# Opening of a two-block transformer kernel: slot order, partial sums, the sum of squares and the place of the x-pair pieces

**Profiler page.** How to read it: one execution, slowest core, us unless ns; L and a number is a source line. 1 busy time by engine, 2 the same in 40 slices (tenths; PEclk the granted TensorE clock), 3 DMA queues, 4 the chain that set the end, 5 groups by cost and what they waited for, 6 DMA issues and landing times.

```text
span 2378.9 us, 28735 instructions
## 1 busy us (share of the span) xinstructions
PE 2356.1 (99%) x11212; PEld 1965.1 (83%) x11212; DVE 1463.5 (62%) x1994; ACT 1141.3 (48%) x1474; POOL 87.2 (4%) x121
## 2 busy tenths in 40 slices
PE   9999999999999999999999999999999999999999
PEld 5678898988889988888888888888788788888777
DVE  7887765554446455776756675666765555455674
ACT  4344455544445454443444445554545555455453
POOL 0000100000000000000000100000100000000010
PEclk9999999999999999999999999999999999999999
DMA  9976543555554457887655555455665555545565
GB/s 397 402 294 208 185 144 121 174 174 186 189 169 140 142 173 257 290 291 245 218 190 190 179 177 167 157 163 185 228 210 188 167 178 168 182 163 176 187 220 177
DMA packets 131242, 478.98 MB, mean 201 GB/s; under 512 B 15282, under 2 KB 15538, under 8 KB 125986
## 3 DMA queue, kind: packets, MB, share of 16 engines
q1 hardware_dynamic: 126080, 458.41, 57.6%
q0 software_dynamic: 3728, 17.76, 2.1%
q10 hardware_dynamic: 1298, 0.97, 0.1%
HBM read 470.80 MB, written 6.29 MB: 201 GB/s over the span
## 4 chain that ended last, share of the span: by engine, by line
PE 90%; DVE 5%; ACT 2%; DMA 1%; issue 1%; DVEq 0%; ACTq 0%
PE G L843 25%; PE G L845 25%; PE G L844 25%; PE A L854 4%; DVE wlo L1474 2%; PE A L843 1%; PE A L845 1%; PE A L844 1%; PE A L925 1%; PE A L905 1%; PE G L839 1%; DMA ada<-in_weights 1%; DVE ada L1488 1%; ACT whi L1130 1%; PE A L998 1%
## 5 line engine op out<-in xcount | busy, mean ns | idle before, releaser
L1474 DVE TENSOR_TENSOR wlo<-raw,whi 128x1024 fp32r<-128x1024 f32 (+2 forms) x778 | 919.7, 1186 | 699.4 <-ACT whi L1130 697.3
L1130 ACT ACTIVATE whi<-raw 128x1024 fp32r<-128x1024 f32 (+2 forms) x778 | 796.8, 1025 | 825.2 <-PE G L845 747.9
L843 PE MATMUL G<-whi,XH 128*128 128x512 f32 (+3 forms) x2804 | 1083.0, 386 | 8.3 <-DVE wlo L1474 6.0
L845 PE MATMUL G<-whi,XL 128*128 128x512 f32 (+3 forms) x2804 | 1067.1, 381 | 0.0
L844 PE MATMUL G<-wlo,XH 128*128 128x512 f32 (+3 forms) x2804 | 1066.3, 380 | 0.0
L843 PEld LDWEIGHTS G<-whi,XH 128*128 128x128 f32 x2804 | 527.1, 188 | 105.3 <-DVE wlo L1474 11.8
L845 PEld LDWEIGHTS G<-whi,XL 128*128 128x128 f32 x2804 | 526.6, 188 | 94.6
L844 PEld LDWEIGHTS G<-wlo,XH 128*128 128x128 f32 x2804 | 527.3, 188 | 90.6 <-issue 0.5
L1488 DVE CUSTOM_DVE_ANT_0 ada<-ada,dil 128x2048 f32<-128x2048 f32 x32 | 75.0, 2347 | 3.3 <-DMA ada<-in_weights 3.2
L843 PE MATMUL A<-whi,XH 128*128 128x512 f32 x180 | 73.4, 408 | 1.5 <-DVE wlo L1474 1.5
L845 PE MATMUL A<-whi,XL 128*128 128x512 f32 x180 | 70.1, 389 | 0.0
(11 more groups left out here) (232 smaller groups left out, 1573.0 us busy)
## 6 DMA issues: line engine op xcount, KB each, us to landing
raw<-in_weights SPq DMA_DIRECT2D x724, 512.0 KB, 3.7
ada<-in_weights SPq DMA_DIRECT2D x32, 1024.0 KB, 11.1
raw<-in_weights SPq DMA_DIRECT2D x80, 384.0 KB, 3.1
raw<-in_weights SPq DMA_DIRECT2D x16, 288.0 KB, 3.0
spill<-nat POOLq DMA_DIRECT2D x8, 512.0 KB, 5.2
CP<-spill POOLq DMA_DIRECT2D x8, 512.0 KB, 6.3
raw<-in_weights SPq DMA_DIRECT2D x8, 336.0 KB, 3.1
FT<-in_xT SPq DMA_DIRECT2D x4, 512.0 KB, 5.7
```

The costliest lines, as they stand in the source:

```text
L843: pe.matmul(acc, xh[:, k, half], wh, start=(k == start), stop=False)
L845: ins = pe.matmul(acc, xl[:, k, half], wh, start=False, stop=(k == end - 1))
L1130: ac.activation(whi[r % NSPL][:, 0:2 * cols], raw[o.home[n]][:, 0:2 * cols], ACT.Copy).then_inc(hi_done, 1)
L1474: ve.tensor_tensor(wlo[r % NSPL][:, 0:2 * cols], raw[o.home[n]][:, 0:2 * cols], whi[r % NSPL][:, 0:2 * cols].bitcast(F32), ALU.subtract).t ...
```

**Starting point.**

- median of 3 runs: 2380.54 us (2380.19 to 2381.92)
- profiled execution: time, span: 2380.19 us, 2378.9 us
- TensorE (PE) busy: 2356.1 us, 99%
- VectorE (DVE) busy: 1463.5 us, 62%
- ScalarE (ACT) busy: 1141.3 us, 48%
- mean granted clock of TensorE: 0.999
- HBM traffic, mean rate: 478.98 MB, 201 GB/s; 397 and 402 GB/s in the first two fortieths of the span
- ada blocks on VectorE (L1488): 32, mean 2347 ns

**Reference program.**

```python
def first_block(x, c, positions, w_ada, b_ada, g_pre, g_post, w_in, ...):
        mod = jnp.einsum('bd,de->be', jax.nn.silu(c), w_ada[layer]) + b_ada[layer]
        shift, scale, gate = jnp.split(mod, 3, axis=-1)
        h = rms_norm(x, g_pre[layer]) * (1.0 + scale[:, None, :]) + shift[:, None, :]
        proj = jnp.einsum('bsd,de->bse', h, w_in[layer])
        ...
```

**Patch.**

`OPEN_SLOTS` has another order, in which groups 6 to 10 take k = 0 and k = 2 one right after the other; these groups sum in the runs (0, 4), (4, 8), (8, 12), groups 2 to 5 as before. `WHOLE` holds other slots: 16 of the first 66 where it had 14. The ada blocks behind slot 15 stand at other places (`due`). The pieces open.1 to open.7 leave `AFTER` and stand right behind the take of the ada block that ends their pair. VectorE adds all squares down to one tile, TensorE sums it with one matmul instead of eight, and twelve dummy matmuls into P[2] go. The squares stand ahead of the silu of c on ScalarE. In the head, VectorE normalizes tile 0 ahead of `take(1)`, and `take(1)` stands behind the reciprocal. ScalarE no longer waits on `normed`.

```diff
--- before.py
+++ after.py
@@ -67,13 +67,14 @@
 RESIDENT = (0, 1)
 PARTIAL = (9, 2, 3, 4, 5, GATE0, 6, 7, 8)
 OPENING = 4
-OPEN_SLOTS = (*((n, 0) for n in STARTED), (0, 2), (1, 2), (2, 2), (3, 2),
-              *((n, k) for k in (4, 6) for n in (2, 3, 0, 1)),
-              *((n, k) for n in (4, 5, 6, 7, 8, 9, GATE0) for k in (2, 4, 6)),
+OPEN_SLOTS = ((2, 0), (0, 0), (3, 0), (1, 0), (4, 0), (5, 0), (6, 0), (7, 0), (6, 2), (7, 2), (8, 0), (8, 2), (9, 0),
+              (9, 2), (GATE0, 0), (GATE0, 2),
+              (0, 2), (1, 2), (2, 2), (3, 2), (2, 4), (2, 6), (3, 4), (3, 6), (0, 4), (0, 6), (4, 2), (4, 4), (4, 6),
+              (1, 4), (1, 6), (5, 2), (5, 4), (5, 6), *((n, k) for n in (6, 7, 8, 9, GATE0) for k in (4, 6)),
               *((n, k) for n in STARTED for k in (8, 10)))
-SEGMENTS = {n: ((0, 2), (2, 8), (8, 12)) for n in PARTIAL}
+SEGMENTS = {n: ((0, 2), (2, 8), (8, 12)) if n in (2, 3, 4, 5) else ((0, 4), (4, 8), (8, 12)) for n in PARTIAL}
 SPARED = (3, 4, 6)
-WHOLE = frozenset([*range(OPENING), 6, 9, 12, 15, 18, 21, 27, 33, 39, 45])
+WHOLE = frozenset([*range(OPENING), 5, 8, 11, 14, 17, *range(24, 66, 6)])
 SOURCES = {"w_in": ("w_in", 0), "w_ada": ("w_ada", 0), "w_kv_b": ("w_kv_b", 0), "w_mla": ("w_mla_proj", 0),
            "w_dil": ("w_dil_proj", 0), "w_o": ("w_o", 0), "w_a": ("w_in_a_2", 0), "w_oa": ("w_out_a_2", 0),
            "w_qb": ("w_q_b_2", 0), "w_kvb": ("w_kv_b_2", None), "w_ob": ("w_out_b_2", 0),
@@ -115,7 +116,7 @@
     scale, shift = zip(*(modulation(j) for j in range(KT)))
     plan += [scale[0], shift[0], slots[0], slots[1], scale[1], slots[2], shift[1], slots[3]]
     later = [x for j in range(2, KT) for x in (scale[j], shift[j])]
-    due = [*range(4, 16), *range(18, 34, 2), *range(35, 67, 4)]
+    due = [*range(4, 8), *range(8, 16), *range(17, 41, 3), *range(42, 66, 3)]
     for n, slot in enumerate(slots[OPENING:], OPENING):
         plan.append(slot)
         plan += [x for x, at in zip(later, due) if at == n]
@@ -222,8 +223,7 @@
 }
 
 AFTER = {
-    9: "open.1 rst.1", 13: "open.2", 17: "open.3", 20: "rst.2", 22: "late.0", 24: "rot.0", 30: "rst.3", 40: "open.4",
-    42: "open.5", 46: "open.6", 48: "rot.1", 50: "rot.2", 52: "rot.3", 54: "rot.4", 64: "open.7",
+    9: "rst.1", 13: "rst.2", 22: "late.0", 24: "rot.0", 30: "rst.3", 48: "rot.1", 50: "rot.2", 52: "rot.3", 54: "rot.4",
     66: "p1.0", 304: "p2.0", 345: "r1.0", 346: "r1.1", 347: "r1.2", 348: "r1.3",
     352: "r1.4", 353: "r1.5", 354: "r1.6", 355: "r1.7", 384: "p2.1", 432: "rms.0 np0.0 np0.1",
     433: "nx0.0 nx0.1 np0.2", 531: "r2.0", 532: "r2.1", 538: "r2.2", 539: "r2.3", 540: "r2.4", 541: "r2.5",
@@ -478,6 +478,8 @@
             while n < len(self.plan) and self.slot_of.get(n, s) <= s:
                 if self.slot_of.get(n) not in self.whole:
                     self.walk.append(("take", n, 0))
+                if self.plan[n][0] == "ada" and self.plan[n][2] < 2048 and self.plan[n][2] // 128 % 2:
+                    self.walk.append(("piece", "open", self.plan[n][2] // 256))
                 n += 1
             return n
 
@@ -644,8 +646,8 @@
     moved = [sem(f"moved_G{n}") for n in range(4)] + [sem(f"moved_A{n}") for n in range(4)]
     hi_done, lo_done, modulated, gated = (sem(n) for n in ("hi_done", "lo_done", "modulated", "gated"))
     x_hi, x_lo, side_hi, rows_made, rows_gp = (sem(n) for n in ("x_hi", "x_lo", "side_hi", "rows_made", "rows_gp"))
-    squared, sq_added, rst_root, normed, h_ready = (
-        sem(n) for n in ("squared", "sq_added", "rst_root", "normed", "h_ready"))
+    squared, sq_added, rst_root, h_ready = (
+        sem(n) for n in ("squared", "sq_added", "rst_root", "h_ready"))
     csil_done, ang_done, ang_abs, ang_cos, tables = (sem(n) for n in ("csil_done", "ang_done", "ang_abs", "ang_cos", "tables"))
     ones_set, kz_set, kzi_set = sem("ones_set"), sem("kz_set"), sem("kzi_set")
     cos_done, roped, doubled, negmaxed, exped, silued, mv_copied = (
@@ -1076,13 +1078,8 @@
                 pe.wait_ge(ident_landed, 16)
 
         first_rows()
-        for n in range(2):
-            pe.wait_ge(sq_added, n + 1)
-            for k in range(4):
-                ins = pe.matmul(P[3][:, 0:T], ones[:, :], sqx[:, 8 * n + k, :], start=(n + k == 0), stop=(n + k == 4))
-        ins.then_inc(squares_summed, 1)
-        for _ in range(12):
-            pe.matmul(P[2][:, 0:T], ones[:, :], sqx[:, 0, :], start=True, stop=True)
+        pe.wait_ge(sq_added, 1)
+        pe.matmul(P[3][:, 0:T], ones[:, :], sqx[:, 0, :], start=True, stop=True).then_inc(squares_summed, 1)
         open_products()
         for kind, a, b in o.walk:
             if kind == "slot" and a >= OPENING:
@@ -1111,7 +1108,6 @@
 
         def tile_rows(k):
 
-            ac.wait_ge(normed, k + 1 if k < 2 else 3 + k // 4)
             ac.wait_ge(modulated, shift_no(k))
             ac.activation(FT[:, k, :], FT[:, k, :], ACT.Identity, bias=mods[:, k:k + 1],
                           scale=small[:, 40 + k:41 + k]).then_inc(h_ready, 1)
@@ -1436,11 +1432,12 @@
         stick_step = [0, 0, 0]
         ac.dma_start(crow, i["c"][0:1, :]).then_inc(c_landed, 16)
         ac.dma_start(cols_, i["cols"][:, 0:48]).then_inc(cols_landed, 16)
+        squares(0)
         silu_of_c(0)
-        squares(0)
+        squares(1)
         silu_of_c(1)
-        for n in range(1, 4):
-            squares(n)
+        squares(2)
+        squares(3)
         silu_of_c(2)
         silu_of_c(3)
         ac.wait_ge(moved[3], 1)
@@ -1515,10 +1512,10 @@
             ve.scalar_tensor_tensor(out=small[:, 40 + k:40 + k + n], in0=mods[:, 16 + k:16 + k + n], scalar=1.0,
                                     in1=cols_[:, 32 + k:32 + k + n], op0=ALU.add, op1=ALU.mult)
 
-        def norm_rows(k, n):
-
-            ve.tensor_tensor(FT[:, k:k + n, :], FT[:, k:k + n, :],
-                             rst[:, None, :].to_broadcast([128, n, T]), ALU.mult).then_inc(normed, 1)
+        def normed(k, n):
+
+            return ve.tensor_tensor(FT[:, k:k + n, :], FT[:, k:k + n, :],
+                                    rst[:, None, :].to_broadcast([128, n, T]), ALU.mult)
 
         def pair_rows(j):
             ve.wait_ge(x_hi, j + 1)
@@ -1987,7 +1984,7 @@
             if kind == "open":
                 pair_rows(step)
             elif kind == "rst":
-                norm_rows(4 * step, 4)
+                normed(4 * step, 4)
             elif kind in ("qk", "mq", "qi"):
                 if step == 0:
                     rope(job)
@@ -2029,20 +2026,28 @@
 
         recip_step, gg_step, stats_step, early = {}, [], [0], [0, 0]
         sum_at = [vector_step, 0]
-        for n in range(2):
-            ve.wait_ge(squared, 2 * n + 2)
-            ve.tensor_tensor(sqx[:, 8 * n:8 * n + 4, :], sqx[:, 8 * n:8 * n + 4, :], sqx[:, 8 * n + 4:8 * n + 8, :],
-                             ALU.add).then_inc(sq_added, 1)
+        ve.wait_ge(squared, 2)
+        t = own(ve.tensor_tensor(sqx[:, 0:4, :], sqx[:, 0:4, :], sqx[:, 4:8, :], ALU.add))
+        for n in (2, 3):
+            ve.wait_ge(squared, n + 1)
+            ve.wait_ge(vector_step, t)
+            t = own(ve.tensor_tensor(sqx[:, 0:4, :], sqx[:, 0:4, :], sqx[:, 4 * n:4 * n + 4, :], ALU.add))
+        for n in (2, 1):
+            ve.wait_ge(vector_step, t)
+            ins = ve.tensor_tensor(sqx[:, 0:n, :], sqx[:, 0:n, :], sqx[:, n:2 * n, :], ALU.add)
+            if n > 1:
+                t = own(ins)
+        ins.then_inc(sq_added, 1)
         take(0)
         ve.wait_ge(squares_summed, 1)
         ve.tensor_scalar(rst, P[3][:, 0:T], 1.0 / D, EPS, ALU.mult, ALU.add).then_inc(moved[3], 1)
-        take(1)
         ve.wait_ge(rst_root, 1)
         t = own(ve.reciprocal(rst, rst))
         ve.wait_ge(vector_step, t)
-        norm_rows(0, 1)
-        norm_rows(1, 1)
-        norm_rows(2, 2)
+        normed(0, 1)
+        take(1)
+        normed(1, 1)
+        normed(2, 2)
         for n in range(OPENING, o.blocks[OPENING - 1]):
             if plan[n][0] == "ada":
                 take(n)
```

**Forecast.** TensorE, nearly without a gap and fed by a saturated VectorE, was taken as the bound. Start 0, stall 3 and whole slots 1.4, less some 0.4 for stalls that go, gave about +4 us: 2384.5 us, range 2378.5 to 2390.5.

**Outcome.** The edit cost 0.58% of the run time.

The changed kernel took 2394.9 us (median; 2393.8 to 2395.0) beside 2380.4 us of the kernel before, 1.0058 times the time, with a 95% interval of 1.0041 to 1.0076. It is 14.5 us slower.

What follows compares the result with a forecast made beforehand.

Steps and rivals of the forecast that it cites:

- the late start: Ahead of the first product TensorE idles without dummy matmuls, so it starts at half rate: about 2.5 us, mostly inside the stall.
- The first product starts at about 21.7 us as before, change near 0: Start of the kernel: more VectorE steps but no wait for sixteen matmuls, so the first product comes at about 21.7 us again.
- Without the dummy matmuls the first stretch runs at half rate, a delay of about 2.5 us: First products: TensorE, idle ahead of them, runs the first stretch at half rate, a delay of about 2.5 us.
- This delay lies mostly inside the stalls: The 2.5 us of the slow start lies mostly inside the 3 us net stall from the x-pair pieces.
- VectorE waits 1.9 us at each of three pieces: Ahead of slot 17: ScalarE starts each piece only when VectorE has finished, and VectorE waits about 1.9 us, three times.
- The three waits, partly hidden in VectorE's idle time and in its waits for DMA, make a net stall of 3 us: Ahead of slot 17: part hides in VectorE's 0.73 idle us and later DMA waits, leaving 3 us net stall.
- Two more whole slots, +1.4 us: Weight slots: whole ones rise from 14 to 16, at 3.43 us each against 2.72 for a split one: +1.4 us.

**Why the prediction was wrong.**

The prediction was 2384.5 us with a range up to 2390.5; the kernel took 2394.9 us. The kernel got slower, as forecast, though the prediction gave 0.5 to a time within 0.2% and 0.38 to a slower one, and the pieces were named as the place of the loss. One term was too small by more than three times, and another, the late start, was counted as hidden and wasn't.

**The main cause of the outcome is the place of the x-pair pieces, and it was measured both ways.** In such a piece ScalarE modulates two x tiles and makes their rounded copy, and VectorE makes the rest. With the pieces alone put back to places of the table, the changed kernel took 2385.0 us instead of 2394.9, at 1.0015 of the kernel before instead of 1.0058: some 10 of 14.5 us. The same move made alone in the kernel before cost 10.1 us by the medians (2391.0 against 2380.9 us) and 8.6 us by the ratio (1.0036, interval 1.0023 to 1.0050). Directly behind its modulation block a piece makes two engines that work through one list wait for each other: ScalarE stands still until VectorE has finished the block, for 8.9 us in the case of the third piece, with evictions and weight copies behind it; then VectorE stands still until ScalarE has done two rows and a copy (1.82 us), and once more for the weight copy behind them (1.23 us). Two to four slots further down the list VectorE does other blocks meanwhile, and hardly waits: between 40 and 130 us its wait for the x copy fell from 7.3 to 0.4 us, and it came to the split of slot 16 (the slot behind the longest stall) at 74.60 us instead of 82.37.

Point by point, the step as predicted and what came:

- *The first product starts at about 21.7 us as before, change near 0.* It started at 22.51 us, 0.83 us later. ScalarE now loads a table for the squares and, at 6.14 us, a second one for silu, 1.28 us, which stands in the chain that led to the product. That it accounts for the 0.83 us was not tried by itself. A small miss.
- *Without the dummy matmuls the first stretch runs at half rate, a delay of about 2.5 us.* The half rate came, for four instructions: 3.41 us instead of 1.82, a delay of 1.6 us. Together with the later start, slot 4 came 2.41 us late. That this is close to the 2.5 us is luck: the term was 0.9 us too large, and the 0.83 us beside it was put at nothing.
- *This delay lies mostly inside the stalls.* Wrong for the changed kernel. With dummies in it again, the first split slot came 0.86 us earlier, the long stall was as long as before but 0.85 us earlier, and the span was 0.8 us shorter: nothing was hidden. It is right only in the old slot order, where the new head alone cost 0.3 us (ratio 1.0004, interval 0.9994 to 1.0013), as the old stalls shrank from 1.9 to 0.2 us. In the changed kernel the late start reached VectorE as well: ScalarE's evictions waited for TensorE's slot 4, with a weight copy behind them, and VectorE waited 3.43 us for this copy, 1.79 us in the kernel before and 2.61 us with the dummies in. So what feeds TensorE ahead of the long stall was late too. (With the new head in the old order VectorE waited 3.36 us there as well, but its waits for DMA between 23 and 97 us fell from 3.6 to 1.8 us; in the changed kernel, with the pieces, none of them is left to shrink.)
- *VectorE waits 1.9 us at each of three pieces.* It did, 1.82 us each time.
- *The three waits, partly hidden in VectorE's idle time and in its waits for DMA, make a net stall of 3 us.* **This is the step that failed.** TensorE stood idle 8.2 us between 40 and 130 us (1.87, 0.51, 0.21, 0.36, 4.29, 0.93) against 1.9 us in the kernel before (0.36, 0.60, 0.92), 6.3 us more, and behind the two long stalls two slots ran at half rate and lost 1.7 us each. So the term measured 6.3 + 3.4 = 9.7 us. Two things were left out: ScalarE's queue behind the blocked piece, with the evictions that TensorE waits for (1.87 us) and the weight copies that VectorE waits for (1.23 us on top of 1.82, twice); and that a stall of TensorE can be followed by half rate. A third was put too high, what could hide. VectorE was busy 19.27 of 20 us before, and between 23 and 97 us it waited 3.6 us for DMA. These DMA waits did go, but the waits at three pieces were 7.9 us, not 5.7, and the late start added 1.6 us to another.
- *Two more whole slots, +1.4 us.* Six slots with one whole take 17.05 us after as before, so the price of a whole slot stands, 3.43 against 2.72 us. The number of whole slots was not tried by itself.

By the traces the sum is 2.4 (start) + 6.3 (idle) + 3.4 (half rate behind stalls) + 1.4 (whole slots, by their price) = 13.5 us of the 14.2 us by which the spans differ; 0.7 us are not assigned. What is left with the pieces put back, 3.7 us in the span, is about the start (2.6 there) and the whole slots (1.4) once more, with stalls of 1.75 us against 1.9.

**The pieces don't add up one by one.** With only the third piece moved four slots down the list the ratio fell from 1.0058 to 1.0035, 5.5 us (4.1 us by the start of slot 30), for the stall of 4.29 us became 0.46 and the half rate behind it went. With only the first piece moved two slots down the first stall went altogether, and the time stayed within the uncertainty (ratio 1.0055; 0.65 us by the start of slot 30): the next stall grew from 0.51 to 2.36 us, and the slot at half rate took 5.29 us instead of 4.44. All pieces together gave 10.6 us at the same slot. Where VectorE sets the pace, a stall taken away ahead of its limit comes back at the next one.

**The clock.** The granted clock was 0.50, the lower of the two levels, 1.2 of 2.4 GHz, for most of the slots behind both long stalls, and matmuls started every 0.43 us instead of 0.23. The Trainium skill, "TensorE: Matmul & The Clock Gate", section "Part 1: The HAM clock gate", says that the lower level is the default, which activity lifts and idling brings back; this trace agrees, with 0.50 behind idle times of 1.87 and 4.29 us, though in another run an idle time of 2.36 us was followed by 1.00. Its section "HAM oscillation — how this bites in real kernels" tells how waits inside a kernel put the next matmuls at half rate again and again; here it happened twice, for 3.4 of the 14.5 us.

**What to carry to other kernels.**

Where several in-order engines walk one common list, don't put a step that goes from engine V to engine S and back to V directly behind V's long operation: leave one independent operation of V between, and have S's urgent work (evictions, copies that V needs) ahead of the step. Count, beside the wait itself, what stands in S's queue behind it. In this kernel an engine that was busy 96% of the time in the stretch could not take up 7.9 us of new waits, and a slot at half rate came on top of each of the two long stalls of TensorE, 1.7 us each. And where executions of one kernel differ by microseconds far behind the edit, compare the start of a common slot as well as the times.

**What the runs showed of the hardware that was not expected.**

- An idle time of 1.87 us was enough to be followed by half rate. One of 1.95 us (the kernel before with the pieces moved) and one of 2.36 us (the changed kernel with the first piece moved) were not. After 2.06 us TensorE ran at full rate for 1.5 us first and then fell.
- How long the half rate lasts differs too: the split slot behind a stall of 4.29 us took 4.44 us in one kernel and 5.29 us in another, 1.7 and 2.6 us more than at full rate. And the same idle time of 1.79 us near the end, from code that the edit doesn't touch, was followed by the full rate in one execution and by half rate in another, where the fifteenth matmul behind it started 6.08 us after the first instead of 3.28. By these runs a stall of about 2 us can bring nothing or nearly 3 us on top.
- The granted clock of the first 40 us is given as 1.00, while the first four product instructions took 3.41 us and the next four 1.72. At the start of this program the durations of the instructions tell the rate, not that column.
